# The outputs of gated linear attention computed channel-major, inside tile 15, with their norm by a sum over ones

## The chip, the cores and the metric

One core of one Trainium2 chip. The metric is the device time of the kernel in microseconds, the median of several executions.

## The reference, cut to what matters

Two layers (`DEPTH`), 256 prompt tokens and 64 sample tokens, 320 in all, in five chunks of 64; four GLA heads with 128 key and 256 value channels. The change touches only how `o` and its RMSNorm below are formed; `A` is the in-chunk score matrix.

```python
# one head, one chunk of 64 tokens, S the state ahead of the chunk
b = cumsum(g)
o_state = (q * exp(b)) @ S                 # 64x128 by 128x256
o       = o_state + A @ v                  # A: 64x64, v: 64x256
S_new   = exp(b_last) * S + (k * exp(b_last - b)).T @ v
...
og = rmsnorm(og, g_norm).reshape(B, T, G_VW) * silu(rg)   # norm over the 256 channels of a head
ub = og @ w_pb
```

## The kernel before

A layer runs in stages, and each stage is a row of weight tiles on TensorE: a tile is 128 output channels by 320 tokens, eight groups of three 320-column matmuls (the float32 product is split into a high and a low half: `x_hi,w_hi`, `x_lo,w_hi`, `x_hi,w_lo`). ScalarE makes the high half of each weight (`hi`), VectorE the low half (`lo`), two tiles ahead. The first stage, mix, has four passes a layer of 16 tiles each; a pass handles two attention heads and one GLA head, and the small matmuls of both are placed between or inside the tiles. The GLA outputs come after tile 14, token-major (tokens on partitions, 256 channels as columns), into three banks; ScalarE squares them with a row sum, scales them by the reciprocal root, and TensorE transposes them after tile 15, so that VectorE can multiply them with the norm weight and the gate in the layout of the next stage (channels on partitions). After tile 15 TensorE also forms the second attention head's output (`values`) and the column sums of its squares, before tile 0 of the next pass.

Of the kernel before, what the change touches and what calls it, by code (L numbers as in the profile page):

```python
# [22 lines left out]
ALU = mybir.AluOpType  # L23
# [3 lines left out]
P = 128  # L27
DEPTH = 2
D = 1024
KC = D // P  # L30
# [92 lines left out]
def encoder(nc, A, O):  # L123
# [27 lines left out]
    def sb(name, shape, dt=F32, where=ctx):  # L151
        return where.enter_context(nc.sbuf_tensor(name, shape, dt))

    def sem(name):
        return ctx.enter_context(nc.semaphore(name))
# [13 lines left out]
    sqt = sb("sqt", [P, T])  # L169
    rstd = sb("rstd", [P, T])  # L170
    agT = sb("agT", [RANK, T])
    g_sum = sb("g_sum", [P, 3])
    g_rstd = sb("g_rstd", [P, 3])
    w_ag = sb("w_ag", [P, KC, RANK])
    w_agg = sb("w_agg", [P, KC, RANK])
    ga2 = sb("ga2", [RANK, GH * GDK])
# [2 lines left out]
    with ExitStack() as where:  # L179
        k_raw = sb("k_raw", [P, 2, UW], where=where)  # L180
        v_past = sb("v_past", [P, 2, UW], where=where)
        s_past = sb("s_past", [P, GDV], where=where)
        E = sb("E", [P, NL + 2, T], where=where)
        ebl = sb("ebl", [P, NCH], where=where)
        qg = sb("qg", [P, T], where=where)
        kg = sb("kg", [P, T], where=where)
        kdT = sb("kdT", [P, 3, P], where=where)
        vgT = sb("vgT", [P, 2, T], where=where)
        vg_tok = sb("vg_tok", [P, 3, GDV], where=where)
        a_msk = sb("a_msk", [P, NL + 1, CH], where=where)  # L190
        a_sum = sb("a_sum", [P, 3, CH], where=where)
        z = sb("z", [P, 2, T], where=where)
        rot = sb("rot", [P, 2, T], where=where)
        kr = sb("kr", [P, 2, T], where=where)
        qr = sb("qr", [P, 2, T], where=where)
        vz = sb("vz", [P, 2, T], where=where)
        kcT = sb("kcT", [P, 2, PAST], where=where)
        mx = sb("mx", [P, 5], where=where)
        nb = sb("nb", [P, 5], where=where)
        sums = sb("sums", [P, 5], where=where)  # L200
        coef = sb("coef", [P, 5], where=where)
        p0 = sb("p0", [P, 2, P], where=where)
        p1 = sb("p1", [P, 2, 2 * P], where=where)
        p_s = sb("p_s", [P, PAST + TS], where=where)
        dmat = sb("dmat", [P, TS], where=where)
        attT = sb("attT", [P, 576], where=where)
        o_sq = sb("o_sq", [P, T], where=where)
        rs = sb("rs", [P, 2, T], where=where)
        zg = sb("zg", [P, GH, T], where=where)
        k_tok = sb("k_tok", [P, 3, UW], where=where)  # L210
        v_tok = sb("v_tok", [P, 3, UW], where=where)
        S = sb("S", [P, 4, GDV], where=where)
        S_smp = sb("S_smp", [P, GDV], where=where)
        gab = sb("gab", [P, 2 * KC, T], where=where)
        oag = sb("oag", [P, 2 * KC, T], where=where)
    o_sb, zr, og_tok, sig = vz, vgT, vg_tok, rot
    og_sq = [qr[:, :, :].rearrange("p a t -> p (a t)")[:, 0:GDV], qr[:, :, :].rearrange("p a t -> p (a t)")[:, GDV:2 * GDV], z[:, 0, 0:GDV]]
    mix_hi, mix_lo = oag[:, 0:KC, :].bitcast(F32R), oag[:, KC:2 * KC, :].bitcast(F32R)
    lg = gab[:, 2 * KC - GH:2 * KC, :]
    with ExitStack() as where:  # L220
# [76 lines left out]
    pairs_done = sem("pairs_done")  # L297
    a_ready = sem("a_ready")
    og_done = sem("og_done")
    og_scaled = sem("og_scaled")  # L300
    og_trans = sem("og_trans")
    gsum_clear = sem("gsum_clear")
    sig_ready = sem("sig_ready")

    shuffled = sem("shuffled")
# [58 lines left out]
    def rows(tile):  # L364
        return TS if tile == 2 else P
# [166 lines left out]
    def _(act):  # L532
# [51 lines left out]
            act.wait_ge(raw_in[0], 32)  # L584
            nc.scalar.copy(w_hi[:, t, :, :], w_raw[:, 0, :, t * P:(t + 1) * P]).then_inc(hi_ready, 1)
        act.wait_ge(consts_in, 16)
        nc.scalar.copy(g_sum[:, :], cst[:, K_ONE:K_ONE + 3]).then_inc(gsum_clear, 1)

        act.wait_ge(lsum_ready, 1)
        nc.scalar.activation(lexp[:, :, :], lsum[:, :, :], ACT.Exp).then_inc(lexp_ready, 1)  # L590
# [1 line left out]
        with act.Fori(0, DEPTH) as l:  # L592
# [18 lines left out]
            with act.Fori(0, MIX_IT) as j:  # L611
                tb, tb8 = base(l, j, MIX_N, 0)
                v = act.snap(l * MIX_IT + j + 1)
                st = Steps(act, act_mix, v * 7 - 7, 7)

                def at(per, k):
                    return v * per + (k - per)
# [33 lines left out]
                for t in range(MIX_N):  # L651
# [36 lines left out]
                    if t == 14:  # L688
                        att_copy(1)
                    if t == 15:  # L690
                        wait_plain(act, consts_in, result_read, l * RESULTS + j * MIX_N + (14 + CREDIT_RES))
                        sigmoid(gab[:, bass.ds(j * 2, 2), :], act_gate, l * (4 * MIX_IT) + j * 2).then_inc(gates_ready, 1)
                        act.wait_ge(gsum_clear, 1)
                        for pair in range(3):
                            n = rows(pair)
                            act.wait_ge(og_done, at(3, pair + 1))
                            ins = nc.scalar.activation(og_sq[pair][0:n, :], X[2 + pair][0:n, 0:GDV], ACT.Square,
                                                       accum_out=g_sum[0:n, pair:pair + 1])
                        st.put(ins)
                        st.wait()  # L700
                        st.put(nc.scalar.activation(g_rstd[:, :], g_sum[:, :], ACT.Ln, scale=1.0 / GDV, bias=cst[:, K_EPS:K_EPS + 1]))
                        st.wait()
                        st.put(nc.scalar.activation(g_rstd[:, :], g_rstd[:, :], ACT.Exp, scale=-0.5))
                        st.wait()
                        for pair in range(3):
                            n = rows(pair)
                            ins = nc.scalar.activation(og_tok[0:n, pair, :], X[2 + pair][0:n, 0:GDV], ACT.Copy, scale=g_rstd[0:n, pair:pair + 1])
                        ins.then_inc(og_scaled, 1)
                        rms(rs[:, 0, :], X[1], 1.0 / DV, o_rstd, st, o_sum, at(2, 1))
                o_copy(1, X[0])  # L710
                rms(rs[:, 1, :], X[5], 1.0 / DV, o_rstd, st, o_sum, at(2, 2))
                st.close()

# [88 lines left out]
    def _(dve):  # L802
# [47 lines left out]
        with dve.Fori(0, DEPTH) as l:  # L850
# [18 lines left out]
            with dve.Fori(0, MIX_IT) as j:  # L869
                tb = dve.snap(l * TILES + j * MIX_N)  # L870
                rb = dve.snap(l * RESULTS + j * MIX_N)
                v = dve.snap(l * MIX_IT + j + 1)
                st = Steps(dve, dve_mix, v * 17 - 17, 17)

                def at(per, k):
                    return v * per + (k - per)
# [137 lines left out]
                def head_out(h):  # L1014
                    dve.wait_ge(o_rstd, at(2, h + 1))
                    stt(oag[:, bass.ds(j * 2 + h, 1), :], o_sb[:, h:h + 1, :], cur[:, U_SUB:U_SUB + 1], rs[:, h:h + 1, :],
                        ALU.mult, ALU.mult).then_inc(branch_ready, 1)
                head_out(0)
                st.wait()
                for e in range(2):  # L1020
                    dve.wait_ge(og_trans, at(2, e + 1))
                    ins = stt(oag[:, bass.ds(j * 2 + KC + e, 1), :], X[2 + e][:, None, 0:T], cur[:, U_GN + e:U_GN + e + 1], zr[:, e:e + 1, :],
                              ALU.mult, ALU.mult)
                ins.then_inc(branch_ready, 1)
                head_out(1)
                st.close()

# [93 lines left out]
    def _(pe):  # L1121
# [48 lines left out]
        with pe.Fori(0, DEPTH) as l:  # L1170
# [13 lines left out]
            with pe.Fori(0, MIX_IT) as j:  # L1184
# [73 lines left out]
                def gla_outputs():  # L1258

                    pe.wait_ge(state_ready, at(5, 4))  # L1260
                    pe.wait_ge(att_copied, 6 * v)
                    pe.wait_ge(s_past_in, 16 * v)
                    for c in range(1, NCH):
                        old = S[:, c - 1, :] if c < NCH - 1 else s_past[:, :]
                        mm(X[2 + c // 2][chunk_rows(c), 0:GDV], E[:, NL + 1, c * CH:(c + 1) * CH], old, start=True, stop=False)
                    for c in range(NCH):
                        ins = mm(X[2 + c // 2][chunk_rows(c), 0:GDV], a_sum[chunk_rows(c), c // 2, :], vg_tok[chunk_rows(c), c // 2, :],
                                 start=c == 0, stop=True)
                        if c % 2 or c == NCH - 1:
                            ins.then_inc(og_done, 1)  # L1270

                for t in range(MIX_N):
                    pe.wait_ge(result_read, rb + (t - 1 + CREDIT_RES))
                    tile(tb, t, x_hi, x_lo, chunk_wait=(xlo_ready, xc) if t == 0 else None,
                         between={7: scores(0), 11: scores(1)}.get(t, ()))
                    if t == 5:

                        pe.wait_ge(rope_ready, at(2, 1))
# [45 lines left out]
                    if t == 13:  # L1324
                        att_transposes(1)
                        own_sum(4, X[5][:, 0:GDV]).then_inc(u_done, 1)
                    if t == 14:
                        gla_outputs()
                        pe.wait_ge(o_squared, at(4, 2))
                        mm(X[1][:, 0:T], ones, o_sq[:, :], start=True, stop=True).then_inc(o_sum, 1)  # L1330
                    if t == 15:
                        values(1, X[0])
                        pe.wait_ge(og_scaled, v)
                        for e in range(2):
                            for i in range(3):
                                n = rows(i)
                                last = nc.tensor.transpose(X[2 + e][:, i * P:i * P + n], og_tok[0:n, i, e * P:(e + 1) * P], ident[0:n, 0:n])
                            last.then_inc(og_trans, 1)
                        pe.wait_ge(state_ready, 5 * v)
                        pe.wait_ge(o_squared, 4 * v)  # L1340
                        mm(X[5][:, 0:T], ones, o_sq[:, :], start=True, stop=True).then_inc(o_sum, 1)
# [159 lines left out]
```

## Time and profile before

| | |
|---|---|
| time, median of 3 (lowest, highest) | 1556.12 us (1547.46, 1557.91) |
| the profiled execution's time, its span | 1557.91 us, 1556.2 us |
| mean granted clock of TensorE, share of full speed | 0.965 |
| busy, share of the span: TensorE matmuls, weight loads | 94%, 88% |
| VectorE, ScalarE, GpSimd | 56%, 40%, 16% |
| chain that ended last: TensorE, DMA, GpSimd, issue, VectorE, ScalarE | 80%, 5%, 5%, 5%, 3%, 1% |

In a row, L1265 is line 1265 of the kernel, PE is a matmul on TensorE and PEld a weight load, which overlaps matmuls; DVE is VectorE and ACT ScalarE. `X<-S,E 128*64 128x256` is a matmul of a 128-row, 64-column weight with 256 columns passed through. A float32 matmul is recorded as two instructions, with a weight load each; the tiles' matmuls are one each. An interval in square brackets is the idle time of that engine ahead of the row and what ended it.

### The profile page before, as it was taken

How to read it: one execution, taken by the hardware profiler on the slowest of the kernel's cores; microseconds unless marked ns; L12 is line 12 of the kernel's file. 1: busy time of each engine (PE TensorE's matmuls, PEld its weight loads, DVE VectorE, ACT ScalarE, POOL GpSimd, SP SyncE). 2: the span in 40 equal slices, each digit the busy share in tenths (PEclk: the TensorE clock that was granted, in tenths of full speed). 3: DMA queues.
4: the chain of work that ended last, by engine and by line, in shares of the span. 5: the costliest groups of instructions: out<-in, count | busy, mean ns of one | idle time of the engine just before them, and what ended most of it. 6: DMA issues, size and time to landing. Idle time of an engine off the chain costs nothing.

```text
span 1556.2 us, 27318 instructions
## 1 busy us (share of the span) xinstructions
PE 1470.6 (94%) x9877; PEld 1364.2 (88%) x9877; DVE 866.2 (56%) x1396; ACT 629.5 (40%) x1085; POOL 256.7 (16%) x295
## 2 busy tenths in 40 slices
PE   3999999999999999999858999999999999999996
PEld 1889888898899999999837888888988999999996
DVE  3465646555556555555335556565655565554554
ACT  2434353443643443333232352534346343433342
POOL 3302003030005000022313021030300040000233
PEclk9999899898999999999969899999999999999998
DMA  4344334464244454544637544455543444445442
GB/s 140 87 113 130 88 107 126 103 117 99 84 144 157 138 160 136 163 140 152 110 49 106 94 122 109 94 115 130 113 109 108 135 154 144 151 146 164 149 149 69
DMA packets 195153, 190.80 MB, mean 123 GB/s; under 512 B 9078, under 2 KB 192188, under 8 KB 195100
## 3 DMA queue, kind: packets, MB, share of 16 engines
q1 hardware_dynamic: 191984, 181.76, 44.5%
q0 software_dynamic: 2688, 7.35, 1.2%
q10 hardware_dynamic: 428, 1.03, 0.2%
q8 instruction: 29, 0.48, 0.1%
q14 instruction: 24, 0.20, 0.0%
HBM read 181.45 MB, written 8.65 MB: 122 GB/s over the span
## 4 chain that ended last, share of the span: by engine, by line
PE 80%; DMA 5%; POOL 5%; issue 5%; DVE 3%; ACT 1%; SPq 0%; DVEq 0%; ACTq 0%; POOLq 0%
PE big L1136 23%; PE big L1138 21%; PE big L1137 21%; DMA w_raw<-in_w_in 5%; PE X L1300 2%; POOL E L505 2%; PE X L1256 2%; POOL rot L512 1%; POOL E L506 1%; PE X L1218 1%; PE X L1146 1%; PE X L1225 1%; PE X L1175 1%; PE X L1212 1%; PE X L1411 1%
## 5 line engine op out<-in xcount | busy, mean ns | idle before, releaser
L1136 PE MATMUL big<-x_hi,w_hi 128*128 128x320 f32 x1984 | 645.2, 325 | 12.5 <-DVE z L884 8.1
L1137 PE MATMUL big<-x_lo,w_hi 128*128 128x320 f32 x1984 | 621.6, 313 | 0.0
L1138 PE MATMUL big<-x_hi,w_lo 128*128 128x320 f32 x1984 | 621.5, 313 | 0.0
L813 DVE TENSOR_TENSOR w_lo<-w_raw,w_hi 128x1024 fp32r<-128x1024 f32 (+1 forms) x330 | 414.7, 1259 | 142.5 <-ACT w_hi L537 142.4
L1136 PEld LDWEIGHTS big<-x_hi,w_hi 128*128 128x128 f32 x1984 | 379.9, 191 | 47.1 <-issue 24.8
L537 ACT CAST w_hi<-w_raw 128x1024 fp32r<-128x1024 f32 x328 | 330.3, 1036 | 158.0 <-PE big L1138 83.1
L1137 PEld LDWEIGHTS big<-x_lo,w_hi 128*128 128x128 f32 x1984 | 380.8, 192 | 2.1
L1138 PEld LDWEIGHTS big<-x_hi,w_lo 128*128 128x128 f32 x1984 | 380.2, 192 | 0.0
L472 POOL TENSOR_TENSOR sqt<-xT 128x320 f32<-128x320 f32 x56 | 57.4, 1025 | 636.0 <-DVE xT L1089 422.8
L1136 PE MATMUL big<-h_hi,w_hi 128*128 128x320 f32 x352 | 108.9, 309 | 0.0
L1138 PE MATMUL big<-h_hi,w_lo 128*128 128x320 f32 x352 | 108.7, 309 | 0.0
L1137 PE MATMUL big<-h_lo,w_hi 128*128 128x320 f32 x352 | 108.7, 309 | 0.0
L627 ACT ACTIVATE p<-X,nb 128x128 f32<-128x128 f32 (+1 forms) x64 | 26.0, 418 | 169.4 <-DVE nb L904 169.4
L760 ACT CAST h_hi<-f3z 128x640 f32 (+1 forms) x22 | 16.0, 727 | 140.4 <-DVE f3z L1073 140.4
L474 POOL TENSOR_TENSOR ssq<-ssq,sqt 128x320 f32<-128x320 f32 x56 | 69.9, 1248 | 4.4
L505 POOL TENSOR_TENSOR E<-E 128x160 f32<-128x160 f32 x48 | 37.3, 778 | 186.2 <-DVE E L940 186.2
L1070 DVE TENSOR_TENSOR f3z<-big,rstd 128x320 f32<-128x320 f32 x44 | 21.6, 492 | 81.3 <-PE big L1138 81.3
L1136 PEld LDWEIGHTS big<-h_hi,w_hi 128*128 128x128 f32 x352 | 66.2, 188 | 0.1
L1137 PEld LDWEIGHTS big<-h_lo,w_hi 128*128 128x128 f32 x352 | 66.2, 188 | 0.0
L1138 PEld LDWEIGHTS big<-h_hi,w_lo 128*128 128x128 f32 x352 | 66.2, 188 | 0.0
L1012 DVE TENSOR_TENSOR gab<-big,rstd 128x320 f32 x32 | 15.7, 490 | 66.7 <-PE big L1138 65.7
L567 ACT ACTIVATE x_hi<-xT,cur 128x320 fp32r<-128x320 f32 x48 | 25.5, 558 | 59.0 <-DVE xT L1056 31.4
(218 smaller groups left out, 1802.0 us busy)
## 6 DMA issues: line engine op xcount, KB each, us to landing
w_raw<-in_w_in SPq DMA_DIRECT2D x130, 512.0 KB, 7.5
w_raw<-in_w_f SPq DMA_DIRECT2D x120, 512.0 KB, 4.2
w_raw<-in_w_pb SPq DMA_DIRECT2D x16, 512.0 KB, 4.4
w_raw<-in_w_pa SPq DMA_DIRECT2D x16, 512.0 KB, 4.0
w_raw<-in_w_o SPq DMA_DIRECT2D x16, 512.0 KB, 4.0
w_raw<-in_w_ple_gate SPq DMA_DIRECT2D x16, 512.0 KB, 4.5
w_raw<-in_w_f SPq DMA_DIRECT2D x16, 384.0 KB, 3.7
k_raw<-in_cache_k SPq DMA_DIRECT2D x8, 256.0 KB, 8.7
```

Source lines behind the costliest of these rows:

```text
L472: nc.gpsimd.tensor_tensor(sqt[:, None, :], xT[:, chunk, :], xT[:, chunk, :], ALU.mult).then_inc(pool_sq, 1)
L474: nc.gpsimd.tensor_tensor(ssq[:, :], ssq[:, :], sqt[:, :], ALU.add).then_inc(pool_acc if n[2] else ssq_ready, 1)
L505: nc.gpsimd.tensor_tensor(o1, ref, first, ALU.subtract).then_inc(args_ready, 1)
L537: nc.scalar.copy(w_hi[:, t % 4, 0:nk, :], w_raw[:, (t // 2) % 2, 0:nk, (t % 2) * P:(t % 2 + 1) * P]).then_inc(hi_ready, 1)
L567: nc.scalar.activation(x_hi[:, m, :], xT[:, m, :], ACT.Copy, scale=cur[:, col + m:col + m + 1]).then_inc(xhi_ready, 1)
L627: nc.scalar.activation(dst, src, ACT.Exp, bias=nb[:, n:n + 1], scale=DH ** -0.5, accum_out=sums[:, n:n + 1]).then_inc(probs_ready, 1)
L813: tt(w_lo[:, t % 4, 0:nk, :], w_raw[:, (t // 2) % 2, 0:nk, (t % 2) * P:(t % 2 + 1) * P], w_hi[:, t % 4, 0:nk, :].bitcast(F32), ALU.subtrac ...
L1136: mm(out, wh, xh[:, k0 + k, :], start=start and k == 0, stop=False)
L1137: mm(out, wh, xl[:, k0 + k, :], start=False, stop=False)
L1138: last = mm(out, wl, xh[:, k0 + k, :], start=False, stop=stop and k == nk - 1)
L1256: return mm(out, kdT[chunk_rows(c), c // 2, :], vg_tok[chunk_rows(c), c // 2, :], start=True, stop=True)
L1300: last = mm(X[1 + pair][chunk_rows(c), lev * CH:(lev + 1) * CH], lhs, rhs, start=True, stop=True)
```

## The change

The GLA outputs are computed with the channels on partitions: the state (or `vg_tok`) is the weight, and `E` (or `a_sum`) passes through, 64 columns for each chunk, once for each half of the 256 channels. They are given out as a generator, which tile 15 steps after each of its eight groups: even chunks of both halves, then odd chunks of both halves, then the first attention head's sum over ones. ScalarE squares the result of both halves at t == 15, ahead of the gates' sigmoid; TensorE sums the squares over the channels by a matmul with ones; `rms` gives the reciprocal root; VectorE multiplies by weight and root, then by the gate. The transposes, the row sums, and the scaling on ScalarE are gone.

```diff
@@ ScalarE, t == 15 and after
+                        for e in range(2):
+                            act.wait_ge(og_done, at(2, e + 1))
+                            nc.scalar.activation(og_q[:, e, :], X[2 + e][:, 0:T], ACT.Square).then_inc(og_squared, 1)
                         wait_plain(act, consts_in, result_read, l * RESULTS + j * MIX_N + (14 + CREDIT_RES))
                         sigmoid(gab[:, bass.ds(j * 2, 2), :], act_gate, l * (4 * MIX_IT) + j * 2).then_inc(gates_ready, 1)
-                        act.wait_ge(gsum_clear, 1)
-                        for pair in range(3):
-                            n = rows(pair)
-                            act.wait_ge(og_done, at(3, pair + 1))
-                            ins = nc.scalar.activation(og_sq[pair][0:n, :], X[2 + pair][0:n, 0:GDV], ACT.Square,
-                                                       accum_out=g_sum[0:n, pair:pair + 1])
-                        st.put(ins)
-                        st.wait()
-                        st.put(nc.scalar.activation(g_rstd[:, :], g_sum[:, :], ACT.Ln, scale=1.0 / GDV, bias=cst[:, K_EPS:K_EPS + 1]))
-                        st.wait()
-                        st.put(nc.scalar.activation(g_rstd[:, :], g_rstd[:, :], ACT.Exp, scale=-0.5))
-                        st.wait()
-                        for pair in range(3):
-                            n = rows(pair)
-                            ins = nc.scalar.activation(og_tok[0:n, pair, :], X[2 + pair][0:n, 0:GDV], ACT.Copy, scale=g_rstd[0:n, pair:pair + 1])
-                        ins.then_inc(og_scaled, 1)
                         rms(rs[:, 0, :], X[1], 1.0 / DV, o_rstd, st, o_sum, at(2, 1))
                 o_copy(1, X[0])
+                rms(rs[:, 2, :], X[4], 1.0 / GDV, og_rstd, st, og_sum, v)
                 rms(rs[:, 1, :], X[5], 1.0 / DV, o_rstd, st, o_sum, at(2, 2))
@@ VectorE, end of a pass
                 head_out(0)
+                dve.wait_ge(og_rstd, v)
+                for e in range(2):
+                    st.put(stt(og_t[:, e, :], X[2 + e][:, 0:T], cur[:, U_GN + e:U_GN + e + 1], rs[:, 2, :], ALU.mult, ALU.mult))
                 st.wait()
-                for e in range(2):
-                    dve.wait_ge(og_trans, at(2, e + 1))
-                    ins = stt(oag[:, bass.ds(j * 2 + KC + e, 1), :], X[2 + e][:, None, 0:T], cur[:, U_GN + e:U_GN + e + 1], zr[:, e:e + 1, :],
-                              ALU.mult, ALU.mult)
-                ins.then_inc(branch_ready, 1)
+                tt(oag[:, bass.ds(j * 2 + KC, 2), :], og_t[:, :, :], zr[:, :, :], ALU.mult).then_inc(branch_ready, 1)
                 head_out(1)
@@ TensorE
                 def gla_outputs():
                     pe.wait_ge(state_ready, at(5, 4))
-                    pe.wait_ge(att_copied, 6 * v)
-                    pe.wait_ge(s_past_in, 16 * v)
-                    for c in range(1, NCH):
-                        old = S[:, c - 1, :] if c < NCH - 1 else s_past[:, :]
-                        mm(X[2 + c // 2][chunk_rows(c), 0:GDV], E[:, NL + 1, c * CH:(c + 1) * CH], old, start=True, stop=False)
-                    for c in range(NCH):
-                        ins = mm(X[2 + c // 2][chunk_rows(c), 0:GDV], a_sum[chunk_rows(c), c // 2, :], vg_tok[chunk_rows(c), c // 2, :],
-                                 start=c == 0, stop=True)
-                        if c % 2 or c == NCH - 1:
-                            ins.then_inc(og_done, 1)
+                    for parity, e in ((0, 0), (0, 1), (1, 0), (1, 1)):
+                        if parity:
+                            pe.wait_ge(og_even, at(2, e + 1))
+                        for c in range(parity, NCH, 2):
+                            out = X[2 + e][:, c * CH:(c + 1) * CH]
+                            ec = slice(e * P, (e + 1) * P)
+                            old = None if c == 0 else (S[:, c - 1, ec] if c < NCH - 1 else s_past[:, ec])
+                            if old is not None:
+                                if c == NCH - 1:
+                                    pe.wait_ge(s_past_in, 16 * v)
+                                mm(out, old, E[:, NL + 1, c * CH:(c + 1) * CH], start=True, stop=False)
+                            last = mm(out, vg_tok[chunk_rows(c), c // 2, ec], a_sum[chunk_rows(c), c // 2, :],
+                                      start=old is None, stop=True)
+                        last.then_inc(og_done if parity else og_even, 1)
+                        yield
+                    pe.wait_ge(o_squared, at(4, 2))
+                    mm(X[1][:, 0:T], ones, o_sq[:, :], start=True, stop=True).then_inc(o_sum, 1)
...
-                         between={7: scores(0), 11: scores(1)}.get(t, ()))
+                         between={7: scores(0), 11: scores(1), 15: gla_outputs()}.get(t, ()))
...
-                    if t == 14:
-                        gla_outputs()
-                        pe.wait_ge(o_squared, at(4, 2))
-                        mm(X[1][:, 0:T], ones, o_sq[:, :], start=True, stop=True).then_inc(o_sum, 1)
                     if t == 15:
                         values(1, X[0])
-                        pe.wait_ge(og_scaled, v)
+                        pe.wait_ge(og_squared, 2 * v)
                         for e in range(2):
-                            for i in range(3):
-                                n = rows(i)
-                                last = nc.tensor.transpose(X[2 + e][:, i * P:i * P + n], og_tok[0:n, i, e * P:(e + 1) * P], ident[0:n, 0:n])
-                            last.then_inc(og_trans, 1)
+                            last = mm(X[4][:, 0:T], ones, og_q[:, e, :], start=e == 0, stop=e == 1)
+                        last.then_inc(og_sum, 1)
                         pe.wait_ge(state_ready, 5 * v)
                         pe.wait_ge(o_squared, 4 * v)
                         mm(X[5][:, 0:T], ones, o_sq[:, :], start=True, stop=True).then_inc(o_sum, 1)
```

## Rows read from the trace of the kernel before

**Rows 1.** Timeline, a pass in the first layer, end of tile 14: start us, us, engine, line, operation, operands.

```profile
309.32 0.86 PE L1265 MATMUL X<-S,E 128*64 128x256 f32 x5
...
310.33 1.05 PEld L1267 LDWEIGHTS X<-vg_tok,a_sum 64*64 64x64 f32 x10 [0.39 <-issue]
...
311.77 0.30 PEld L1330 LDWEIGHTS X<-o_sq,cst 128*128 128x128 f32 x2 [0.39 <-issue]
```

**Rows 2.** Timeline, same pass, after tile 15, to the next pass's tile 0.

```profile
316.60 0.33 PE L1247 MATMUL X<-attT,v_past 128*128 128x64 f32 x2
...
317.45 1.21 PE L1337 MATMUL X<-cst,vg_tok 128*128 128x128 f32 x6
...
318.59 0.81 PE L1341 MATMUL X<-o_sq,cst 128*128 128x320 f32 x2
...
319.29 0.41 PE L1136 MATMUL big<-x_hi,w_hi 128*128 128x320 f32 x1
```

**Rows 3.** Timeline, same pass, first of the sigmoid's three ScalarE steps.

```profile
306.68 0.74 ACT L559 ACTIVATE gab<-gab  x1
```

More of the change, by code:

```diff
@@ L171, in encoder @@
     agT = sb("agT", [RANK, T])
-    g_sum = sb("g_sum", [P, 3])
-    g_rstd = sb("g_rstd", [P, 3])
     w_ag = sb("w_ag", [P, KC, RANK])
@@ L207, in encoder @@
         o_sq = sb("o_sq", [P, T], where=where)
-        rs = sb("rs", [P, 2, T], where=where)
+        rs = sb("rs", [P, 3, T], where=where)
         zg = sb("zg", [P, GH, T], where=where)
@@ L215, in encoder @@
         oag = sb("oag", [P, 2 * KC, T], where=where)
-    o_sb, zr, og_tok, sig = vz, vgT, vg_tok, rot
-    og_sq = [qr[:, :, :].rearrange("p a t -> p (a t)")[:, 0:GDV], qr[:, :, :].rearrange("p a t -> p (a t)")[:, GDV:2 * GDV], z[:, 0, 0:GDV]]
+    o_sb, zr, og_t, sig, og_q = vz, vgT, z, rot, qr
     mix_hi, mix_lo = oag[:, 0:KC, :].bitcast(F32R), oag[:, KC:2 * KC, :].bitcast(F32R)
@@ L299, in encoder @@
     og_done = sem("og_done")
-    og_scaled = sem("og_scaled")
-    og_trans = sem("og_trans")
-    gsum_clear = sem("gsum_clear")
+    og_even = sem("og_even")
+    og_squared = sem("og_squared")
+    og_sum = sem("og_sum")
+    og_rstd = sem("og_rstd")
     sig_ready = sem("sig_ready")
@@ L586, in _ @@
         act.wait_ge(consts_in, 16)
-        nc.scalar.copy(g_sum[:, :], cst[:, K_ONE:K_ONE + 3]).then_inc(gsum_clear, 1)
         act.wait_ge(lsum_ready, 1)
@@ L613, in _ @@
                 v = act.snap(l * MIX_IT + j + 1)
-                st = Steps(act, act_mix, v * 7 - 7, 7)
+                st = Steps(act, act_mix, v * 5 - 5, 5)
                 def at(per, k):
@@ L872, in _ @@
                 v = dve.snap(l * MIX_IT + j + 1)
-                st = Steps(dve, dve_mix, v * 17 - 17, 17)
+                st = Steps(dve, dve_mix, v * 19 - 19, 19)
                 def at(per, k):
```

## The prediction

> TensorE bounds the kernel here: it is busy 94% of the span, and at the end of each mix pass it goes from one tile to the next with gaps of tenths of a microsecond only. The change acts on that engine, eight times (two layers of four passes).
>
> Today a pass spends 2.45 us on the GLA outputs, from 309.32 to 311.77, 0.39 us of it an idle gap where the array changes from 128 to 64 rows, and 0.39 us another on the way back [rows 1]; the transposes take 1.14 us, from 317.45 to 318.59 [rows 2]. Both go, 3.6 us together.
>
> In their place come 18 products instead of nine, each run as two instructions: 36 of 64 columns. Half the columns does not halve the cost, because a short instruction lasts as long as its weight load. Six such with two changes of row count took 0.85 us, from 316.60 to 317.45 [rows 2], 0.14 us each, so 36 cost 5.1 us. The new order alternates 128-row and 64-row products about 20 times where that rate holds 12; I add an estimated 0.6 us. The two sums over ones are four instructions of 320 columns; two took 0.70 us with their wait, to 319.29 [rows 2], so about 1.0 us for four. That is 6.7 us for 3.6.
>
> ScalarE adds a wait. Its sigmoid, three steps of the 0.74 us at 306.68 or a little more [rows 3], about 2.4 us, runs today under tile 14; now it queues behind squares that need tile 15's interleaved products, and the last attention copy and square, for which TensorE waits, follow it. I estimate 0.9 us of stall. The freed ScalarE work was hidden already.
>
> Sum: 3.1 + 0.9 = 4.0 us a pass, 32 us in eight. A drop of the granted clock inside the interleaved tile would add to it.
>
> The strongest way to the other side: if short instructions pair up in the array at 0.06 us each and the stall is hidden, 36 cost 2.2 us, and the pass falls by 0.4 us beside the removed drain at tile 14, for about 1550 us.
>
> I predict 1588 us, range 1562 to 1614; faster by over 1% 0.10, within 1% 0.20, slower by over 1% 0.70.

## The result, and the profile after

The change made the kernel slower.

| | before | after |
|---|---|---|
| median (lowest, highest), us | 1553.09 (1547.46, 1557.91) | 1623.03 (1621.48, 1630.96) |
| span of the profiled execution, us | 1556.2 | 1626.9 |
| mean granted clock of TensorE, share of full speed | 0.965 | 0.940 |
| TensorE matmuls, busy us (share) | 1470.6 (94%) | 1541.7 (95%) |

The ratio is 1.046, 95% interval [1.0423, 1.0498]: 69.9 us more, 8.7 us for each of the eight mix passes on average.

All of it lies between the first matmul of tile 14 and the first of the next pass's tile 0. Read from the starts of the tiles' matmuls, that stretch lasted 13.7 us before and 22.4 to 22.5 us after, in each of the six passes that another one follows. Tiles 0 to 13 of all eight passes sum to 627 us in both traces.

The windows of the second pass of layer 1, before. The columns: length, then busy time of TensorE's matmuls and weight loads, VectorE, ScalarE, GpSimd, then the granted clock, the DMA share and GB/s.

```profile
213.80:220.40 6.60, 6.60 (x46) 5.11 (x45) 3.97 (x6) 4.56 (x12) 1.09 (x2) 1.00 0.67 224
220.40:227.50 7.10, 7.10 (x47) 6.02 (x45) 1.99 (x4) 3.46 (x11) 0.00 (x0) 1.00 0.47 155
```

The same two tiles after:

```profile
227.10:230.70 3.60, 3.60 (x26) 3.60 (x26) 1.59 (x3) 1.15 (x3) 1.09 (x2) 1.00 0.57 185
230.70:249.50 18.80, 18.80 (x83) 15.49 (x81) 3.31 (x5) 5.18 (x10) 0.00 (x0) 0.73 0.30 102
```

Tile 14 lost the 3.0 us that followed it, and tile 15 with what follows it grew from 7.1 to 18.8 us. The clock there was 0.73 of full speed, where it had been 1.00. The first pass in finer windows shows where it was low:

```profile
132.20:136.60 4.40, 4.40 (x25) 3.51 (x24) 2.17 (x3) 0.00 (x0) 0.00 (x0) 0.99 0.27 68
136.60:146.60 10.00, 10.00 (x33) 8.67 (x34) 0.00 (x0) 3.71 (x7) 0.00 (x0) 0.50 0.22 75
```

For 10 us of this pass the engine ran at half of its 2.4 GHz, and such a stretch stands in tile 15 of each of the eight passes. The timeline of that pass, in place of [rows 1, 2, 3] (start, duration, engine, line, operation):

```profile
131.99 0.31 PE L1122 MATMUL big<-x_hi,w_lo 128*128 128x320 f32 x1
132.22 0.29 PEld L1258 LDWEIGHTS X<-a_sum,vg_tok 64*128 64x128 f32 x2 [0.19 <-issue]
132.23 0.43 PE L1258 MATMUL X<-a_sum,vg_tok 64*128 64x64 f32 x2
...
132.59 0.43 PE L1257 MATMUL X<-E,S 128*128 128x64 f32 x2
...
132.95 0.43 PE L1258 MATMUL X<-a_sum,vg_tok 64*128 64x64 f32 x2
...
134.04 0.41 PE L1120 MATMUL big<-x_hi,w_hi 128*128 128x320 f32 x1
...
136.49 0.61 PE L1120 MATMUL big<-x_hi,w_hi 128*128 128x320 f32 x1
136.90 0.47 PE L1121 MATMUL big<-x_lo,w_hi 128*128 128x320 f32 x1
...
137.88 0.69 PE L1258 MATMUL X<-a_sum,vg_tok 64*128 64x64 f32 x2
...
138.50 0.69 PE L1257 MATMUL X<-E,S 128*128 128x64 f32 x2
...
139.12 0.69 PE L1258 MATMUL X<-a_sum,vg_tok 64*128 64x64 f32 x2
139.74 0.63 PE L1120 MATMUL big<-x_hi,w_hi 128*128 128x320 f32 x1
...
143.44 0.73 ACT L557 ACTIVATE gab<-gab  x1
...
146.86 0.31 PE L1121 MATMUL big<-x_lo,w_hi 128*128 128x320 f32 x1
...
148.66 1.34 PE L1324 MATMUL X<-qr,cst 128*128 128x320 f32 x4
...
149.65 0.39 PEld L1328 LDWEIGHTS X<-o_sq,cst 128*128 128x128 f32 x2 [0.15 <-issue]
149.84 0.70 PE L1328 MATMUL X<-o_sq,cst 128*128 128x320 f32 x2
...
150.53 0.41 PE L1120 MATMUL big<-x_hi,w_hi 128*128 128x320 f32 x1
```

The starts tell the pace, since matmuls overlap. At full clock a product (two instructions) starts every 0.36 us (132.23, 132.59, 132.95), so an instruction costs 0.18 us. After 136.5 the tile's own matmuls take 0.47 us instead of 0.31, and a product starts every 0.62 us (137.88, 138.50, 139.12). Full clock is back at 146.86. From there to the next pass, the values and the sums take about 3.4 us, as long as values, transposes and sum took before. Ahead of the last sum the weight loads were idle for 0.15 us, which the trace puts down to issue and not to ScalarE.

### The profile page after: what moved, and what is told of

It reads as the page before. It is cut to its first block, busy times and chain, and to the rows that moved or that the text cites. A ratio compares the mean times of both kernels' runs of the same rounds, so it can differ in the third digit from the quotient of the medians.

```text
span 1626.9 us, 27470 instructions
## 1 busy us (share of the span) xinstructions
PE 1541.7 (95%) x10005; PEld 1428.1 (88%) x10005; DVE 870.3 (53%) x1404; ACT 619.2 (38%) x1028; POOL 256.6 (16%) x295
## 4 chain that ended last, share of the span: by engine, by line
PE 80%; DMA 5%; issue 5%; POOL 4%; DVE 3%; ACT 2%; SPq 0%; DVEq 0%; ACTq 0%; POOLq 0%
PE big L1120 22%; PE big L1121 20%; PE big L1122 20%; DMA w_raw<-in_w_in 5%; PE X L1293 2%; PE X L1258 2%; POOL E L503 2%; PE X L1257 2%; POOL rot L510 1%; PE X L1240 1%; PE X L1209 1%; PE X L1202 1%; POOL E L504 1%; PE X L1130 1%; PE X L1159 1%
## 5 line engine op out<-in xcount | busy, mean ns | idle before, releaser
L1120 PE MATMUL big<-x_hi,w_hi 128*128 128x320 f32 x1984 | 656.2, 331 | 16.5 <-DVE z L869 9.6
L1121 PEld LDWEIGHTS big<-x_lo,w_hi 128*128 128x128 f32 x1984 | 385.2, 194 | 3.0 <-issue 1.6
L1122 PEld LDWEIGHTS big<-x_hi,w_lo 128*128 128x128 f32 x1984 | 384.1, 194 | 0.0
L690 ACT ACTIVATE qr<-X 128x320 f32<-128x320 f32 x16 | 7.0, 437 | 107.2 <-PE X L1258 107.2
```

Source lines behind the costliest of these rows:

```text
L1120: mm(out, wh, xh[:, k0 + k, :], start=start and k == 0, stop=False)
L1121: mm(out, wh, xl[:, k0 + k, :], start=False, stop=False)
L1122: last = mm(out, wl, xh[:, k0 + k, :], start=False, stop=stop and k == nk - 1)
```

## The experiments

Two traces leave three causes mixed: the number of short instructions, the order in which 64-row and 128-row weights alternate, and the place inside the tile. "A drop" below is a stretch at half clock. The theory put down ahead of the runs: the long stretch of short instructions brings the drop, wherever it stands, and each change of row count costs time by itself. The rival: the interleaving with wide matmuls brings the drop. Each ratio is against executions of the kernel before that belong to the same set of runs. Low stretches that begin as the last pass of a layer ends, before and after alike, are not counted.

| products | drop in tile 14 or 15 | tile 14 to next tile 0, us | median, us | ratio, 95% interval |
|---|---|---|---|---|
| before: 9, token-major, after tile 14 | none | 13.7 | | |
| token-major, inside tile 15 | none | 14.9 to 15.0 | 1562.76 | 1.0063 [1.0034, 1.0093] |
| the change: 18, alternating, inside tile 15 | all 8 passes | 22.4 to 22.5 | 1623.03 | 1.046 [1.0423, 1.0498] |
| alternating, after tile 14 | all 8 | 20.6 | 1615.03 | 1.0397 [1.0347, 1.0446] |
| grouped, inside tile 15 | none | 16.2 | 1577.27 | 1.0144 [1.0088, 1.02] |
| grouped, after tile 14 | 2 of 8, after the products | 15.1 to 15.2 (16.8) | 1565.32 | 1.0091 [1.0056, 1.0126] |
| alternating, no accumulation, inside tile 15 | all 8 | 22.4 to 22.5 | 1620.68 | 1.0488 [1.043, 1.0546] |
| paired halves, inside tile 15 | 1 of 8 | 16.5 to 16.6 (21.1) | 1573.52 | 1.0153 [1.0109, 1.0198] |

### The new products in the old place

```diff
-                         between={7: scores(0), 11: scores(1), 15: gla_outputs()}.get(t, ()))
+                         between={7: scores(0), 11: scores(1)}.get(t, ()))
+                    if t == 14:
+                        for _ in gla_outputs():
+                            pass
```

> The changed kernel with its GLA products issued as one block after tile 14, where the old ones stood, instead of inside tile 15; form and order of the products stay. Two causes are to be parted: the products' own cost (in the changed kernel's first pass a pair of instructions took 0.36 us at full clock, 36 instructions so 6.5 us, against 2.45 us for the old block with its sum) and the low clock (1.2 GHz) that tile 15 shows for 10 us of every pass. Theory A: the long stretch of short instructions lowers the clock wherever it stands; then the drop stays, after tile 14, and the time is 1605 to 1622 us. Theory B: the drop comes from putting such products between the tile's wide matmuls; then it is gone, the block lasts about 6.9 us with its sum, 4.3 us a pass more than before, and the time is 1582 to 1594 us.

The drop stayed: of the 8.7 us a pass, moving the products out of the tile gave back 1.8, with a drop of 6.8 us instead of 10. The windows of the second pass:

```profile
226.50:229.50 3.00, 3.00 (x19) 2.42 (x18) 2.36 (x3) 0.00 (x0) 0.00 (x0) 1.00 0.00 1
229.50:237.80 8.30, 8.30 (x32) 7.03 (x33) 0.00 (x0) 3.89 (x7) 0.00 (x0) 0.62 0.38 126
```

And its timeline, where two 64-row products stand next to each other, and where the clock falls inside the block:

```profile
227.34 0.43 PE L1258 MATMUL X<-a_sum,vg_tok 64*128 64x64 f32 x2
227.70 0.43 PE L1257 MATMUL X<-E,s_past 128*128 128x64 f32 x2
228.06 0.66 PE L1258 MATMUL X<-a_sum,vg_tok 64*128 64x64 f32 x4
228.65 0.43 PE L1257 MATMUL X<-E,S 128*128 128x64 f32 x2
...
231.55 0.69 PE L1257 MATMUL X<-E,S 128*128 128x64 f32 x2
232.18 0.69 PE L1258 MATMUL X<-a_sum,vg_tok 64*128 64x64 f32 x2
```

Two neighbours of one row count took 0.59 us (228.06 to 228.65), where two of different row counts take 0.72 (227.34 to 228.06). No wide matmul stands within the block, and yet the pace went from 0.36 to 0.62 us at 231.55. So the interleaving is not needed for the drop.

### The old products in the new place

```diff
+                        if c % 2 == 0:
+                            yield            # in the token-major gla_outputs, which tile 15 now steps
...
-                    if t == 14:
-                        gla_outputs()
```

> The kernel before with its own token-major products, nine of 256 columns, given out inside tile 15 in five portions instead of after tile 14; squares, scaling and transposes as before. Theory A (the clock falls by the number of short instructions): 18 instructions are too few, no drop in tile 15, and only the changes between tile and products are paid, about 0.2 us for each portion: 1555 to 1564 us. Theory B (it falls by the interleaving): a drop of some 10 us in each tile 15, about 4 us lost a pass: 1583 to 1600 us.

No drop in any tile 15; each pass cost 1.2 us more, in the changes between the tile and five portions. So standing between wide matmuls does not bring the drop by itself, for these products. One portion of the second pass, on the timeline:

```profile
222.38 0.31 PE L1138 MATMUL big<-x_hi,w_lo 128*128 128x320 f32 x1
222.61 0.65 PE L1269 MATMUL X<-vg_tok,a_sum 64*64 64x256 f32 x4
223.19 0.41 PE L1136 MATMUL big<-x_hi,w_hi 128*128 128x320 f32 x1
223.44 0.31 PE L1137 MATMUL big<-x_lo,w_hi 128*128 128x320 f32 x1
```

The tile's matmuls follow each other by 0.15 us; at the entry it is 0.23 us (222.38 to 222.61), and the first matmul after the portion takes 0.25 (223.19 to 223.44).

### The new products, 128-row ones first

```diff
                         for c in range(parity, NCH, 2):
-                            (state product, then 64-row product of the chunk)
+                            (state products of the portion)
+                        for c in range(parity, NCH, 2):
+                            (64-row products of the portion)
```

> The changed kernel, inside tile 15 as it is, but in each of the four portions the 128-row state products come first and the 64-row products after them, so that the row count changes 8 times a pass and not about 20; the state products are written and then overwritten instead of accumulated, so the state part is left out of the output, with the same 36 instructions. My theory: a change of row count costs about 0.14 us (a pair took 0.36 us where pairs of one row count took 0.22 in the kernel before), so the products fall from 6.5 to about 5.1 us at full clock: 1595 to 1614 us if the low clock stays, about 1575 us if it goes too. Rival: a 64-column instruction costs 0.18 us in any order, and the time stays at 1618 to 1628 us.

> As one block after tile 14, and all eight state products first, then all ten 64-row products (two changes of row count a pass); again the state part is overwritten and left out of the output, with the same 36 instructions. My theory: 36 instructions at 0.11 us and two changes, 4.3 us, with sum and ends 5.0 us against 2.9: 1566 to 1574 us without a drop of the clock, about 1600 us with one. Rival (0.18 us in any order): 1582 us or more without a drop, about 1615 us with one.

With the same 36 instructions there was no drop inside tile 15 in any pass. (Here the 64-row product overwrites the state product, so the result lacks the state's part.) The window of tile 15 in the second pass:

```profile
216.80:226.00 9.20, 9.20 (x64) 8.50 (x63) 2.36 (x3) 2.52 (x5) 0.00 (x0) 1.00 0.64 207
```

The timeline of that pass, one portion of ten instructions:

```profile
217.12 0.31 PE L1122 MATMUL big<-x_hi,w_lo 128*128 128x320 f32 x1
217.27 0.33 PE L1256 MATMUL X<-E,S 128*128 128x64 f32 x2
217.44 0.39 PE L1256 MATMUL X<-E,s_past 128*128 128x64 f32 x2
217.75 0.88 PE L1258 MATMUL X<-a_sum,vg_tok 64*128 64x64 f32 x6
218.56 0.41 PE L1120 MATMUL big<-x_hi,w_hi 128*128 128x320 f32 x1
```

The portion took 1.29 us; in the changed kernel the like portion took 1.81 (132.23 to 134.04). Its first product, a 128-row one, started 0.15 us after the wide matmul ahead of it; in the changed kernel a 64-row one started 0.24 us after (131.99 to 132.23). From wide matmul to wide matmul the portion thus took 1.44 us and not 2.05, with two changes of row count and not six: 0.15 us a change (0.61 / 4), where the neighbours above gave 0.13. As one block after tile 14, with two changes in all, the 36 instructions took 4.0 us on that run's timeline:

```profile
216.43 0.78 PE L1252 MATMUL X<-E,S 128*128 128x64 f32 x6
...
218.25 2.26 PE L1258 MATMUL X<-a_sum,vg_tok 64*128 64x64 f32 x20
220.44 0.81 PE L1263 MATMUL X<-o_sq,cst 128*128 128x320 f32 x2
```

That is 0.11 us each, 216.43 to 220.44. The rival, 0.18 us in any order, falls. Two of its eight passes had a drop all the same, of 3.4 us each, that began within 0.6 us of the block's end. The median, 1565.32 us, lies just under the range that was expected without a drop. So the number of short instructions, which the theory made the cause of the drop, does not decide it: the same 36 bring a drop into every pass in one order, and into none or two of eight in the other.

### Order against accumulation, and a whole version

The grouped runs also wrote where the changed kernel accumulates; these two runs part that from the order.

```diff
-                                mm(out, old, ..., start=True, stop=False)     # alternating, no accumulation
+                                mm(out, old, ..., start=True, stop=True)
...
+                            for e in range(2):                                # paired halves, accumulated
+                                (state product of half e, chunk c)
+                            for e in range(2):
+                                (64-row product of half e, chunk c)
```

> The changed kernel in its own order (state product, then 64-row product, alternating, 20 changes of row count a pass), but with the state product written and then overwritten as in the grouped runs, so the state part is left out of the output. It parts the order from the accumulation, since the grouped runs changed both. If the order is the cause (changes of row count): as the changed kernel, 1616 to 1630 us, with the low clock in each tile 15. If adding into a bank that was just written is the cause: as the grouped run, 1570 to 1585 us, with none.

> The whole computation, the 36 instructions inside tile 15, with the two halves of the channels taken together: the state products of both halves for a chunk, then the 64-row products of both, accumulated. The row count changes 10 times a pass and not 20; in the grouped run it was 8. If the order is the cause: the products take about 5.0 us at full clock (4.7 in the grouped run and two changes of 0.13 us), the low clock is gone, and the time is 1572 to 1584 us. If accumulation is the cause: the low clock stays, and the time is 1600 us or more.

Without accumulation, but in the old order, the second pass is as in the changed kernel:

```profile
224.10:227.70 3.60, 3.60 (x25) 3.60 (x25) 1.62 (x3) 1.16 (x3) 1.09 (x2) 1.00 0.57 185
227.70:246.50 18.80, 18.80 (x82) 15.43 (x80) 3.31 (x5) 5.20 (x10) 0.00 (x0) 0.73 0.30 102
```

With the halves paired, whole and accumulated, seven passes had no drop, and the first had one. The windows of its first and second pass:

```profile
126.90:130.30 3.40, 3.40 (x24) 3.03 (x23) 2.22 (x3) 0.00 (x0) 0.00 (x0) 1.00 0.47 162
130.30:144.00 13.70, 13.70 (x57) 11.85 (x55) 0.95 (x2) 5.22 (x10) 0.00 (x0) 0.63 0.23 72
...
221.20:234.10 12.90, 12.90 (x82) 11.06 (x80) 3.40 (x5) 5.03 (x10) 0.00 (x0) 1.00 0.44 149
```

The two passes issue the same instructions and differ by the clock, so they give its price: 21.1 us from tile 14 to the next tile 0 with the drop, 16.5 without, 4.6 us.

## Why the prediction was right about the direction and wrong about the size

**The main cause.** Some 50 of the 69.9 us lost come from the order of the new products: they alternate 64-row and 128-row weights, 20 changes of row count in each of eight passes. A change costs 0.13 to 0.15 us, and with this order TensorE's granted clock falls from 2.4 to 1.2 GHz in tile 15 of every pass, the drop. With the same 36 instructions and the 128-row ones first in each of the four portions, the kernel took 1577.27 us and tile 15 had no drop; in the alternating order it took 1620.68 us and had one in all eight passes. Neither of these two versions accumulates (both leave the state's part out of the result), and they issue the same instructions. That is the order shown as the cause, apart from the number of instructions and from the accumulation. The other 20 us are the price of 18 short products in place of nine long ones.

**The sum as it came out, for one pass of 8.7 us.** The stretch from tile 14 to the next pass was 13.7 us before. With the 128-row products first it was 16.2 us, so 2.5 us are the price of 18 short products in four portions in place of nine long ones, with the transposes exchanged for the sums over ones. Twelve more changes of row count at 0.13 to 0.15 us are 1.6 to 1.8 us: 17.8 to 18.0 us, an estimate of the alternating order at full clock. It measured 22.4; the other 4.4 to 4.6 us are the drop. A version that takes both halves of the channels together, with 10 changes of row count, had a drop in one pass and none in the other seven, and there the same instructions took 21.1 and 16.5 us, 4.6 us apart. Over eight passes: 20 us for the short products, 13 to 14 for the order at full clock, 35 to 37 for the drop, 70 in all.

**Step that failed: the clock was left out of the sum.** The prediction said that "a drop of the granted clock inside the interleaved tile would add to it", gave it no time, and set a range up to 1614 us. It came in every pass and cost 4.4 to 4.6 us there, about half of the loss. The trace of before held a price: mix tile 7 with its products and transposes took 12.2 us in five passes and 16.5 in one with 10 us at half clock, 4.3 us more. Without the drop the pass would have lost 4.1 to 4.3 us by the estimate above, near the 4.0 forecast, but that is in part luck: the 0.9 us of a wait that did not come stood in for products and sums that were put too low.

**The short products.** The prediction said that 36 instructions cost 5.1 us by the rate of a stretch with changes, and 0.6 us more for the denser alternation, 5.7 in all. In the first pass two of the four portions ran at full clock and measured 1.81 and 1.82 us. The other two ran at half clock, in 2.31 and 2.30, 8.2 together. At full clock those two would be 1.33 to 1.37, an estimate: the 1.07 that such a portion took with the 128-row products first, and two changes more. That makes about 6.3 for the four. So the sense was right, the half columns bought nothing: in one block after tile 14, with two changes in all, the 36 instructions took 4.0 us, 0.11 us each, where the nine long products had taken 2.45. The size of the alternation was too low: the 0.6 us for eight more changes are under 0.08 us a change, against 0.13 to 0.15.

**The change of row count.** In the changed kernel a 64-row weight load lasted as long as a 128-row one, by the view of the two lines (minimum, median and maximum in ns):

```profile
L1258 PEld LDWEIGHTS X<-a_sum,vg_tok x160: 182/186/335, 132.2 to 1238.1; 64*128 64x128 f32 x160
L1257 PEld LDWEIGHTS X<-E,s_past x32: 186/188/189, 133.3 to 1231.5; 128*128 128x128 f32 x32
```

The Trainium skill, in "TensorE: Matmul & The Clock Gate", section "LDWEIGHTS (loading the stationary operand)", says that a load of few rows takes as long as one of 128, because the columns count; the trace agrees, 186 against 188 ns. The Trainium skill, in "TensorEngine Tiling (Array Packing)", section "Key Properties", also says that a change of tiling mode drains TensorE. The runs fit that, with 0.59 us for two products of one row count and 0.72 us for two of different ones; they show the cost, not the drain itself.

**ScalarE's wait.** The prediction put 0.9 us on the sigmoid that now comes after the squares. The weight loads were idle for 0.15 us ahead of the last sum, put down to issue and not to ScalarE, both with the drop and without it. With the 128-row products first, ScalarE was done 0.19 us before the second head's values were ready for it. This step missed, to the other side.

**The rest.** The transposes did go and the sums over ones took 1.2 us (148.66 to 149.84), against 1.0 forecast. The way to a faster kernel that was named, instructions pairing up at 0.06 us, did not come: in the block with two changes they averaged 0.11. The two gaps of 0.39 us that the prediction read as idle time of the array are gaps of the weight loads: the last long state product started at 310.02 and lasted 0.38 us, and the next product started at 310.33. The 2.45 us for the block stand.

**Placement.** With the old token-major products inside tile 15 the kernel took 1562.76 us, a ratio of 1.0063 [1.0034, 1.0093]: a loss of 1.2 us a pass and no drop. With the new alternating products after tile 14 it took 1615.03 us and kept the drop, of 6.8 us in the second pass instead of 10. So moving the products into the tile was a small part of the loss.

What stays open: why the clock still fell in one pass of eight with the halves paired, and in two of eight behind the block of 128-row and then 64-row products, and what exactly brings the fall. The runs show the order that does it, not the rule.

## What to carry to other kernels

Count changes of row count in a stream of small matmuls, and not only instructions: here each cost 0.13 to 0.15 us at full clock, more than a 64-column instruction's 0.11. When a change puts such a stream into a dense stretch, price half the clock as a case of its own, from a stretch of the same trace that was slow; here it was about 4.5 us a pass, as much as the extra work itself. Where an accumulation pairs a 128-row with a 64-row product, take two outputs in turn: that halved the changes here and brought the whole version to 1573.52 us, still above the kernel before (a ratio of 1.0153).

## What the runs showed of the hardware that was not expected

TensorE's clock fell to half in the middle of work, with no idle gap of the weight loads over 0.19 us in the 8 us ahead of it: in the first pass of the changed kernel at about 136.5 us, after two portions of alternating products and the tile's wide matmuls. It came back after 10 us, at 146.86, with a few wide matmuls and a sum over ones ahead of that. With the same instructions reordered, in portions of 1.29 us instead of 1.81, the clock stayed at 1.00 in tile 15 of all eight passes.
